# One straight program in place of a loop with barriers: a two-layer decoder step on one core

**Trace summary.** How to read it: one execution, slowest core, us unless ns; L and a number is a source line. 1 busy time by engine, 2 the same in 40 slices (tenths; PEclk the granted TensorE clock), 3 DMA queues, 4 the chain that set the end, 5 groups by cost and what they waited for, 6 DMA issues and landing times. The chain is left out here.

```text
span 2118.6 us, 30049 instructions
## 1 busy us (share of the span) xinstructions
PE 1662.1 (78%) x10874; PEld 845.5 (40%) x10874; DVE 1452.1 (69%) x3622; ACT 487.8 (23%) x1411; POOL 670.6 (32%) x614
## 2 busy tenths in 40 slices
PE   7999999878787666666789998997777876676665
PEld 6888667523332111111168876773332421111111
DVE  3557543878778878878736565447877878887786
ACT  2246211211111221111222542112121112111112
POOL 0011000444454444444300110004454444444442
PEclk9999999977887676766799999999787876667668
DMA  5458896999999999999844688969999999999997
GB/s 203 149 203 301 288 382 258 365 411 420 419 413 420 403 419 421 420 417 417 361 177 159 215 319 280 387 240 407 404 420 412 421 419 399 421 421 420 412 417 307
DMA packets 135936, 749.04 MB, mean 354 GB/s; under 512 B 16611, under 2 KB 17100, under 8 KB 57298
## 3 DMA queue, kind: packets, MB, share of 16 engines
q0 software_dynamic: 84640, 588.54, 68.0%
q1 hardware_dynamic: 51138, 158.48, 20.7%
HBM read 735.63 MB, written 11.52 MB: 353 GB/s over the span
## 5 line engine op out<-in xcount | busy, mean ns | idle before, releaser
L1218 PE MATMUL ps<-arena 64*64 64x512 f32 x4096 | 743.4, 826 | 388.5 <-DVE arena L1832 386.6
L2454 POOL DMA_INDIRECT arena<-in_peer_uv,arena x528 | 622.9, 1180 | 784.1 <-PE ps L1218 636.6
L1823 DVE CUSTOM_DVE_ANT_0 arena<-arena,h 128x1024 f32<-128x1024 f32 x512 | 627.3, 1225 | 247.8 <-DMA arena<-in_peer_uv,arena 242.0
L1218 PEld LDWEIGHTS ps<-arena 64*64 64x64 f32 x4096 | 139.8, 164 | 938.7 <-DVE arena L1832 891.5
L572 PE MATMUL ps<-ht_tok,wring 128*128 128x264 f32 (+1 forms) x1536 | 363.5, 395 | 2.7 <-DMA wring<-in_w_in 2.7
L2195 ACT ACTIVATE arena<-arena 128x1 f32<-128x1 f32 x528 | 105.8, 203 | 978.6 <-DVE arena L1823 977.4
L572 PEld LDWEIGHTS ps<-ht_tok,wring 128*128 128x128 f32 x1536 | 293.7, 194 | 72.7 <-issue 16.9
L1832 DVE TENSOR_SCALAR arena<-consts,arena 128x64 f32<-128x64 f32 (+1 forms) x528 | 164.7, 312 | 15.0 <-ACT arena L2195 14.8
L572 PE MATMUL ps<-arena,wring 128*128 128x264 f32 x256 | 63.9, 393 | 0.3 <-DVE arena L1533 0.3
L2431 POOL DMA_DIRECT2D nrow<-in_norm_ffn x2 | 1.1, 533 | 184.9 <-PE ps L922 184.9
L572 PE MATMUL ps<-arena,gate 128*128 128x256 f32 x256 | 58.9, 382 | 0.0
(11 more groups left out here) (373 smaller groups left out, 1796.7 us busy)
## 6 DMA issues: line engine op xcount, KB each, us to landing
arena<-in_pages SPq DMA_DIRECT2D x256, 272.0 KB, 5.0
wring<-in_w_in SPq DMA_DIRECT2D x36, 1024.0 KB, 4.9
arena<-in_peer_uv,arena POOLq DMA_INDIRECT x528, 12.8
h<-in_state_ssm POOLq DMA_DIRECT2D x16, 512.0 KB, 6.5
out<-h POOLq DMA_DIRECT2D x16, 512.0 KB, 6.4
wring<-in_w_ssm_proj SPq DMA_DIRECT2D x8, 1024.0 KB, 10.7
arena<-in_w_out SPq DMA_DIRECT2D x8, 1024.0 KB, 9.6
wring<-in_peer_wq SPq DMA_DIRECT2D x8, 1024.0 KB, 9.7
```

Of the source, the lines that this page charges most:

```text
L1218: last = pe.matmul(ps[to:to + 64, SUM_BANK[t] + i, :], diag[rows, n % DIAGS, 0:64], ring[rows, HOME[n % RING], cols], start=n in TILE_FIRS ...
L1823: dve.tensor_tensor_reduce(ring[:, HOME[k], 0:D_MODEL], ring[:, HOME[k], 0:D_MODEL], tokens, 1.0, 0.0, ALU.mult, ALU.add, dots[:, column(n ...
L2454: pool.indirect_dma_start(ring[:, HOME[k], :], None, table, bass.IndirectOffsetOnAxis(ap=idx[:, TOPK * u + j:TOPK * u + j + 1], axis=0)).t ...
```

**Starting point.**

| | us |
|---|---|
| timed runs | 2123.13, 2124.41, 2126.71 |
| median | 2124.41 |
| profiled execution: span from the first to the last instruction | 2118.6 |
| profiled execution: its own time beside the span | not given by the page |

**Reference program.**

```
h = RMSNorm(x);  proj = h @ w_in -> gate_a, gate_b, z, xBC, dt, c_q, c_kv, k_rope
A = Mamba-2 branch (conv on xBC, chunked scan, gate z, grouped norm) @ w_ssm_proj
B = latent attention (low-rank q and kv, rotary key; samples read 2048 cached positions by pages) @ w_mla_proj
x = x + (sigmoid(gate_a) * A + sigmoid(gate_b) * B) @ w_out
x = x + PEER(RMSNorm(x))   # 8 heads, 16 experts each, one row of u and v per expert
```

**Change tried.** All engines get one block. What was the loop's body is five functions, one per engine, each called for layer 0 and layer 1 with the number as a constant. The first block's and the last block's instructions stand before and behind these calls. The two barriers, the clearing of semaphores and the queue reset are gone. Semaphores count on over both layers: `PER_LAYER` says how far a layer moves each, `BEFORE` what the start has added, and every wait has `since(name)` added to its value. Where a barrier had ordered two layers, a wait on a count now does: on PE for the weight block, the freed wide banks and (in layer 0) DVE's copies; on ACT for the samples' x; on SP for the last expert indices before it overwrites their room; on POOL for the last dot product. `first_block` is waited for by PE and no longer by SP. In the last layer SP no longer loads a block for a third layer. At the end ACT touches a square root before it waits for the samples' tile.

```diff
+BEFORE = {"h_ready": 2, "vector_steps": 2}
+PER_LAYER = {
+    "abs_ready": 1, "acst_ready": 1, "aux_free": 127, "aux_full": 127, "b_rows_load": 32, "bcs_ready": 1, "block0_loads": 240, "block1_loads": 240,
...
-        nc.all_engine_barrier(sems_to_clear=span(sems))
-        with nc.Fori(0, layers) as layer:
-            with nc.Block() as block:
-                @block.tensor
-                def _(pe):
+        def tensor_layer(pe, layer):
+            since = lambda name: BEFORE.get(name, 0) + layer * PER_LAYER[name]
...
+            pe.wait_ge(sem("first_block"), since("first_block") + 16)
+            if layer:
+                pe.wait_ge(sem("wide_free"), since("wide_free") + 4)
             state["w"] = next_block(DC, TAIL[0][1])
             first_tail(0)
...
             act.activation(st[:, 61:62], ones[:, 0:1], ACT.Sqrt)
+            if layer == 0:
+                act.wait_ge(sem("first_loads"), 32)
+            else:
+                act.wait_ge(sem("tile_added"), since("tile_added"))
             squares(h[2], x[:, 2, :], ss[:, 2:3], "x2_squares")
...
             block_of(w_in, XBC, 0)
             vr = ssd("vrows")
+            if layer:
+                sp.wait_ge(sem("idx_ready"), since("idx_ready"))
...
+            if layer + 1 < layers:
                 sp.dma_start(wblock(0, DC, TAIL[0][1]), of_layer("next_first", layer).rearrange("(p c) n -> p c n", c=DC)).then_inc(sem("first_block"), 16)
-                    sp.wait_ge(sem("first_block"), 16)
...
+            if layer:
+                pool.wait_ge(sem("rows_dotted"), since("rows_dotted"))
             pool.dma_start(ssd("cstate")[0:PAD * SAMPLES, :], of_layer("state_conv", layer).rearrange("b k c -> (b k) c")).then_inc(sem("cstate_load"), 16)
...
-                    pool.dma_reset(span(sems))
-            nc.all_engine_barrier(sems_to_clear=span(sems))
-        with nc.Block() as block:
+        with nc.Block() as block:
+            @block.tensor
+            def _(pe):
...
+                pe.wait_ge(sem("vector_steps"), BEFORE["vector_steps"])
+                for layer in range(layers):
+                    tensor_layer(pe, layer)
...
+                for layer in range(layers):
+                    scalar_layer(act, layer)
+                act.activation(st[:, 61:62], ones[:, 0:1], ACT.Sqrt)
+                act.wait_ge(sem("tile_added"), layers * PER_LAYER["tile_added"])
                 act.activation(h[2], x[:, 2, :], ACT.Square, accum_out=ss[:, 2:3]).then_inc(sem("x_squares"), 1)
...
+                for layer in range(layers):
+                    sync_layer(sp, layer)
+                sp.wait_ge(sem("next_ready"), 2 * layers)
                 sp.dma_start(o_yp.rearrange("o (t p) d -> p (o t) d", p=P), hbuf[:, D_MODEL:].rearrange("p (t d) -> p t d", t=2)).then_inc(sem("y_stores"), 16)
-                sp.wait_ge(sem("h_ready"), 1)
+                sp.wait_ge(sem("h_ready"), BEFORE["h_ready"] + layers + 1)
```

More of the change, by code:

```diff
@@ L174, with __init__ @@
 class Ring:
-    def __init__(self, eng, full, free, banks):
+    def __init__(self, eng, full, free, banks, base):
         self.eng, self.full, self.free, self.banks = eng, full, free, banks
-        self.n, self.base = 0, 0
+        self.n, self.base = 0, base
     def fill(self, ahead=0):
@@ L205, in emptied, with __init__ @@
             self.eng.wait_ge(self.free, self.base + self.n + 4)
[L207 to L213, removed]
 class Own:
-    def __init__(self, eng, sem):
-        self.eng, self.sem, self.n, self.base = eng, sem, 0, 0
+    def __init__(self, eng, sem, base):
+        self.eng, self.sem, self.n, self.base = eng, sem, 0, base
     def then(self, ins):
@@ L2478, in build @@
-        with nc.Block() as block:
+                dve.wait_ge(sem("consts_load"), 16)
+                for layer in range(layers):
+                    vector_layer(dve, layer)
+                dve.wait_ge(sem("x_squares"), 2)
+                dve.tensor_scalar(ss[:, 2:3], ss[:, 2:3], 1.0 / D_MODEL, EPS, ALU.mult, ALU.add).then_inc(sem("x_squares_mean"), 1)
+                dve.wait_ge(sem("x_root"), 2)
+                dve.reciprocal(rs[:, 2:3], rt[:, 2:3]).then_inc(sem("vector_steps"), 1)
+                dve.wait_ge(sem("vector_steps"), BEFORE["vector_steps"] + layers * PER_LAYER["vector_steps"] + 1)
@@ new lines, in _ @@
+                dve.scalar_tensor_tensor(out=h[2], in0=x[:, 2, :], scalar=rs[:, 2:3], in1=nrow[:, :], op0=ALU.mult, op1=ALU.mult).then_inc(sem("h_ready"), 1)
+            @block.scalar
+            def _(act):
+                act.wait_ge(sem("root_ready"), 1)
+                act.activation(rt[:, 2:3], ss[:, 2:3], ACT.Sqrt)
+                act.wait_ge(sem("x_load"), 16)
+                for t in range(2):
+                    last = act.activation(h[t], x[:, t, :], ACT.Square, accum_out=ss[:, t:t + 1])
+                last.then_inc(sem("x_squares"), 1)
+                act.wait_ge(sem("x_squares_mean"), 1)
+                act.activation(rt[:, 0:2], ss[:, 0:2], ACT.Sqrt).then_inc(sem("x_root"), 1)
+                act.wait_ge(sem("consts_load"), 16)
+                for layer in range(layers):
+                    scalar_layer(act, layer)
+                act.activation(st[:, 61:62], ones[:, 0:1], ACT.Sqrt)
+                act.wait_ge(sem("tile_added"), layers * PER_LAYER["tile_added"])
+                act.activation(h[2], x[:, 2, :], ACT.Square, accum_out=ss[:, 2:3]).then_inc(sem("x_squares"), 1)
+                act.wait_ge(sem("x_squares_mean"), 2)
+                act.activation(rt[:, 2:3], ss[:, 2:3], ACT.Sqrt).then_inc(sem("x_root"), 1)
@@ L2481, in _ @@
+                sp.dma_start(numbers_held[0:1, :], a["page_table"].rearrange("(o s) k -> o (s k)", o=1)).then_inc(sem("first_loads"), 16)
+                sp.wait_ge(sem("x_zeroed"), 1)
+                sp.dma_start(x[0:SAMPLES, 2, :], a["x_sample"].rearrange("b o d -> (b o) d")).then_inc(sem("first_loads"), 16)
+                for layer in range(layers):
+                    sync_layer(sp, layer)
+                sp.wait_ge(sem("next_ready"), 2 * layers)
                 sp.dma_start(o_yp.rearrange("o (t p) d -> p (o t) d", p=P), hbuf[:, D_MODEL:].rearrange("p (t d) -> p t d", t=2)).then_inc(sem("y_stores"), 16)
-                sp.wait_ge(sem("h_ready"), 1)
+                sp.wait_ge(sem("h_ready"), BEFORE["h_ready"] + layers + 1)
@@ L2495, in _ @@
[L2495 to L2503 removed]
+            @block.gpsimd
@@ L2506, with _ @@
+            def _(pool):
+                for layer in range(layers):
+                    gpsimd_layer(pool, layer)
 _INPUTS = ["x_prompt", "x_sample", "state_ssm", "state_conv", "page_table",
```

3276 lines of the change are left out of this document (1635 added, 1641 removed), and 3 rows, old and new, of the table PER_LAYER.

**Effect.** New time over old: 0.9939, so faster.

The changed kernel is faster, by a little more than forecast. In the first comparison its median is 2112.48 us (6 runs, 2104.02 to 2118.28) against 2125.56 us before, a ratio of 0.9939 with a 95% interval of 0.9918 to 0.9959. Run again beside 23 runs of the kernel before it took 2108.14 us against 2123.18: 0.9923 (0.9902 to 0.9944). The forecast was 2113.7.

A forecast was written before the change was run, and what follows sets the result against it. No engine is busy throughout; three standstills total 9.1 us, with a table load behind them. Span 2118.6 - 0.5 - 5.2 - 1.7 - 3.3 = 2107.9, plus 5.8 to the timed median: 2113.7 us, range 2108 to 2119.5.

The forecast's parts named there:

- The middle seam: Between layer 0 and layer 1: waits replace barrier and jump, PE begins 5.2 us earlier, first block 1.7 us shorter.
- contention with POOL's state loads: Between the layers, POOL's loads delay the first weight block's landing: 0.3 us taken, bounds nothing and 0.8.
- The clock did not fall: Layer 1's first block: after a 1.2 us gap PE keeps its clock, 3.93 us instead of 5.65, 1.7 us gained.
- the cover: Layer 1's start: the samples' norm ends at 1064.1, PE wants it at 1065.2; hidden with 1.1 us to spare.
- The end: After the last addition: ACT waits for it alone, square-root table loaded ahead; 3.3 us gained, bounds 3.3 and 2.0.
- The start: Before layer 0: PE waits for DVE's last copy, 1.0 us earlier, less 0.5 delay; net 0.5, bounds 1.0 and -0.7.
- The contention: At the kernel's start, POOL's loads beside x_prompt and the constants: 0.5 us delay taken, bounds nothing and 1.7.
- the first block's pace: Layer 0's first block left at its slow 6.88 us; running fast at once would win 2.95 us more.
- The clock falls all the same: Rival between the layers, chance 0.12: the 1.7 us are not won, 2115.4 us; with 1.2 lost besides, 2116.6.
- Getting going again: Rival, chance 0.08: restarting causes the standstill, not the barrier; between the layers it shrinks only to 2.35 us, total 2117.3.
- The gathers: Rival in layer 1's gather stage, chance 0.05: POOL's 26.6 us of unexplained waits double without the queue reset, 2140.3 us.
- The constant addresses: SP's and POOL's addresses become constants instead of being worked out from the layer's register: taken as nothing, bounds nothing and one us.

The follow-up runs named there:

- straight traces: Profiled executions of the changed kernel and its variants, layers written out without loop or old barrier; stretch means sum to 2109.14 us against 2123.27 before.
- the two runs in which PE idled for 2.74 and 4.17 us: Kernel before with its loop written out, barriers kept: 2115.61 us; changed kernel with PE waiting for the samples' normed tile ahead of layer 1: 2110.63 us.
- the one test: Changed kernel in a loop of one turn, its zero register added to the layer's number in addresses: 2109.16 us, ratio 0.993; additions did not survive.

**Why the prediction was right.**

**The middle seam** held in each step. The weight block was late next, as forecast: PE waits for its landing, 1.36 us. PE begins 0.65 us after the last addition (forecast 0.44). The contention with POOL's state loads, taken at 0.3, is about 0.1: the block landed 4.9 to 5.2 us after its issue in six straight traces, 5.09 on average, against 5.0 before. The clock did not fall, and the block gave 1.71 us (forecast 1.7). The norm of the samples' tile ended at 1061.66 and PE wanted it at 1062.98, so the cover was there (1.3 us, forecast 1.1).

**The end** held: 3.32 us in this pair of traces for 3.3. ACT followed DVE by 0.03 us.

**The start** gained 1.29 us by the table for the forecast 0.5, and its terms were mis-sized. PE's wait behind DVE's last copy fell from 1.14 to 0.06 us, as forecast. The contention came, but not where I looked first. x_prompt came no later: ACT's squares start at 5.76, 5.0 us after the load was issued at 0.76, against 5.3 before and 4.9 to 5.1 to the landing in its later traces. The constants did come later: they took 7.4 to 7.6 us to land before and 8.4 to 8.8 in the straight versions, and PE's first transposes, which waited for DVE's h, now wait for them. First the kernel before, then the changed one:

```profile
consts<-in_consts SPq DMA_DIRECT2D x1, 746.0 KB, 7.5
10.56 3.65 PE L515 MATMUL ps<-consts,h 128*128 128x128 f32 x16 [10.56 <-DVE h L543]
...
consts<-in_consts SPq DMA_DIRECT2D x1, 746.0 KB, 8.4
10.23 3.68 PE L2447 MATMUL ps<-consts,h 128*128 128x128 f32 x16 [10.23 <-DMA consts<-in_consts]
```

Counted from the issue of x_prompt the transposes begin 0.3 us later on average, for the 0.5 that I took. On the other side SP issues x_prompt at 0.76 and no longer at 0.98, which the sum did not have. So PE begins at 14.82 us on average against 15.80, 0.98 earlier for a net forecast of 0.5. The other 0.31 of the table's 1.29 is the first block's pace. I left it at 6.88 us; it was 5.35 to 6.88 before and 3.93 to 6.40 now, and it follows the moment at which PE's clock first rises (last section), which the runs do not explain.

The Trainium skill, DMA: Bandwidth & Descriptors, section Queues, rings and completion order, lets the queues take turns packet by packet, by which SP's loads would have waited up to 0.8 us for POOL's (an estimate, 336 KB at 416 GB/s). x_prompt shows no such delay and the constants one of about 1.1 us; no run tells POOL's loads from the weight block that SP now queues behind.

**The rivals.** *The clock falls all the same* did not come: after 1.36 us without a product the clock was 1.00 and the block took 3.94 us, while the two runs in which PE idled for 2.74 and 4.17 us show it at half. *Getting going again* fell too: 0.65 us are left of 5.62. Where the 5.62 came from was open in the prediction, and the runs give the loop's turn 4 us, a bare meeting under 0.1 and the old barrier with clearing, reset and block change 1.6. The Trainium skill, Runtime: NRT & Kernel Launch, section Instruction fetch mechanics, says that a taken branch waits for its target to be fetched where that is not already at hand; the run without the loop agrees with a stall at the jump, and its size, 4 us, is from the trace. *The gathers*: from the first to the last of layer 1 it is 2.557 us per gather in the first trace after and 2.539 in the second, against 2.537 before; the excess of the first lies mostly in the stretch at the low clock. POOL's waits for nothing that the trace shows did not double: 26.2 us in 65 pieces, against 26.6 in 70.

**What I mis-sized** besides is the reading of one execution. With layers of 1029.9 and 1029.7 us and only 1.5 us beside the span, the trace that I read took about 2120.1 us and was a short one; its middle standstill (5.62 us) is also below the mean of the five traces, 6.00. The 5.8 us that I added to reach the median do not touch the gain, since the forecast is that median less 10.7. The median of the first comparison lies 1.2 us below the forecast and that of the second 5.6, at the low end of the range, so the nearness of the first is partly luck. The difference of the two profiled spans alone, 2.1 us, would have said that the change does next to nothing.

**Open** is the rest of 3 us beyond the forecast. By the table 0.8 lie in the start and 0.5 in the middle seam, but most in layer 0, 2.1 us, where the two sets overlap (1029.45 to 1034.03 before, 1028.44 to 1031.74 after). Of these, 1.6 us lie ahead of the first gather, and there a layer's length goes with the time that PE spent at the half clock. Over all 26 layers on record the first gather starts 340.7 to 342.5 us after the dense products where that time was nothing, 344.3 to 346.0 where it was 10.2 us, and 349.6 and 350.1 where it was 13.7; in layer 0 it was 6.8 us on average before and 2.9 in the straight versions. From the 31st gather to the last addition all 26 took 609.3 to 612.7 us. The constant addresses, for which the one test failed, are less likely: the kernel with only its loop undone has them too, and its layer 0 took 1032.31 us. So the rest looks like scatter of the clock. No run set the clock, so this is not shown. Nor is it shown why the kernel with only its loop undone fell by about 3 us more than its seams.

**What to carry to other kernels.**

Price a barrier by its parts: here a bare meeting of five engines was nearly free, and the loop's turn, the rest of the old barrier and the clock lost during the standstill cost about 4, 1.6 and 1.8 us. Look behind a standstill of PE as well as at it: the products after 2.7 to 6.9 us of idle time took 1.4 to 2.8 us more here, those after 1.0 to 1.4 us nothing, so shortening the wait was worth more than its own length. And measure a small change by the stretches it touches, in several traces of both kernels: the stretches it does not touch moved here by up to 12.5 us between executions of one kernel.

**What was not expected of the hardware.**

At the start of the kernel a granted clock of 1.00 in the profile's rows is not a measurement. The trace of the changed kernel holds no record of the clock before 19.48 us, and a row without one shows 1.00. At that first record, of the full clock, the pace of the first block changes:

```profile
14.69:19.48 4.79, 4.79 (x11) 3.63 (x12) 2.28 (x5) 0.31 (x3) 0.00 (x0) 1.00 0.21 50
19.48:20.90 1.42, 1.42 (x7) 0.91 (x5) 0.00 (x0) 0.00 (x0) 0.00 (x0) 1.00 0.00 0
```

Ahead of it the records follow each other every 0.45 us, as in the stretch at 0.50 of layer 1 (6 in 2.52 us), and behind it every 0.23 us, as in the 16 records in 3.94 us at the seam. The other traces agree. Where the first record comes ahead of the block, at 14.28 and 13.21 us, the block took 3.93 us; where it comes at 18.88 to 22.11, during the block, 5.35 to 6.88. In two traces of before the clock rose at 13.3 and stood at half again from about 16.8 to 20.2: the block took 5.59 us. With PE busy since 2.35 us the first record stands at 6.04, and the block took 3.93 us.

In the gather stage two executions of one program differed by 4 to 5 us over gathers 10 to 20 of layer 1 (28.15 us against 23.7 in the changed kernel, 28.15 against 23.6 in the kernel before), with a granted clock of 0.64 in one and 0.86 in the other. PE is on the path there: POOL's next gather waits for it.

At 1079.46 of the changed kernel PE waits 1.00 us for the third weight block of layer 1. That wait is 0.54 us in its second trace and absent where the engines meet. In the kernel before it is absent from the first two traces and 1.43, 1.14 and 0.52 us in the other three, so it is no mark of the change; its cause was not followed.
